# A hybrid decoder step on one core: a head loop rolled up again, a head's tail moved back to its own quad, and other slots for convolution and gate steps

## The chip, the cores and the metric

The kernel runs on 1 core of a Trainium2 chip. The metric is the device time of one execution in microseconds (us). A core has engines that each run an instruction stream of their own and meet through semaphores: TensorE (PE, matrix products; PEld is its weight load), VectorE (DVE), ScalarE (ACT), GpSimd (POOL) and SyncE (SP, which here issues the weight loads).

## The reference

Two decoder layers over 288 tokens (256 of a prompt, 8 samples of 4). In each layer

```
x += RMSNorm_post( W_out [ 4 mLSTM | 4 retention | 8 gated-DeltaNet heads ]( RMSNorm_pre(x) ) )
x += RMSNorm_post( squared-ReLU MLP( RMSNorm_pre(x) ) )
```

with D_MODEL 2048, D_FF 8192 and heads of 128. A gated-DeltaNet head does this:

```python
conv = sum(xc[:, w:w + T] * cw[w] for w in range(CONV_W))      # causal, over q, k and v
q3, k3, v3 = jnp.split(jax.nn.silu(conv), 3, axis=-1)
qg = _l2norm(heads(q3, H_C)) * HEAD_DIM ** -0.5
kg = _l2norm(heads(k3, H_C))
g = -jnp.exp(lp['gdn_A_log']) * jax.nn.softplus(ac + lp['gdn_dt_bias'])
beta = jax.nn.sigmoid(bcz)
...
A = jnp.where(strict, dec_in, 0.0) * bc[..., :, None] * jnp.einsum('bhid,bhjd->bhij', kc, kc)
sol = lax.linalg.triangular_solve(eye + A, rhs, left_side=True, lower=True, unit_diagonal=True)
...
yc = jax.nn.silu(gcz) * _head_norm(hc, lp['norm_gdn'], False)
```

All is float32.

## The kernel before

Everything is laid out as features on partitions and the 288 tokens in the free dimension. The large products go through one helper, `unit_part`: a unit is 128 output features, 16 chunks of the contraction, and for each chunk three products (high by high, high by low, low by high part of the float32 numbers; WH and WL are the weight's parts, HH and HL or UH and UL the activation's). A **quad** is four units, cut into 32 **slots**, t = 0 to 31, of two chunks, which is 6 products each. A layer has 52 quads: "first" (the projection of the first head's q, k, v and gate), then one quad for each head, which computes that head's mixer while PE runs the projection of the next head, four for the output projection and 32 for the MLP.

Weights come in pieces of four chunks: SP loads RAW, ACT copies it to WH (`hi_part`, piece (t + 1)/2 + 4 in odd slots, after what else it has in the slot), DVE makes WL = RAW - WH (`lo_part`, piece t//2 + 4 in odd slots). DVE evacuates a unit from PSUM at t = 7, 15, 23 and 31 (`evac`).

The order of the work is written out by hand: in each engine's block, `quad` goes through the slots and issues what is due in each, so a wait of an instruction holds up all behind it on its engine. `walk` issues the quads. Retention heads come first (4), then DeltaNet (8), then mLSTM (4). Before, all head quads are unrolled; output projection and MLP are loops (`Fori`) whose semaphore counts are register expressions.

Of a DeltaNet head, `gdn_front` runs in the quad before the head's own: for the three chunks c = 0, 1, 2 (q, k, v) from slot `CONV_SLOTS[c]` = 8, 16, 24: ACT copies into CB, DVE does the taps, ACT Exp at +`EXP_AFTER[c]`, DVE adds 1 a slot on, ACT Ln and Exp at +`LOG_AFTER[c]` (which is the sigmoid), DVE multiplies one slot later. For c = 0, 1 then follow the l2 norms: ACT Square, PE a product with ONES, ACT Ln and Exp, DVE the multiplication into QK2 (key and query), ACT a copy "spread" (KS4) of the key's sample tokens. In its own quad (`gdn_head`) the head computes AM at t = 3, the first step of the triangular inverse at t = 5 to 7 (`ROOT_SLOT`), five levels at t = 8 to 17 (two slots a level: PE products and a transposition, ACT copies the transposed inverse, DVE masks; then PE again, DVE subtracts), the states from t = 18 on, and the head norm at t = 27 to 31. At t = 24 PE makes u1, ACT copies it, and PE uses it at t = 26.

The end of a DeltaNet head is split on DVE: `gdn_tail` (one instruction, gain and scale) at t = 31, and `gdn_store` (times the gate, then the stores of UH and UL, the input of the output projection) at t = 4 of the next quad. For that the head lies in HHD_C and YY_C, which share the room of QKG, while retention and mLSTM heads use HHD = AM and YY = PM.

`gates` computes all heads' gates and decays: k = -1 is the quad "first", k = 0 the first retention quad. In layer 1, "first" runs units 0 and 1 side by side in t = 0 to 15.

## Time and profile before

| | |
|---|---|
| median of 3 runs | 3190.19 us (3188.08 to 3196.51) |
| the profiled execution | 3188.08 us, its span 3186.5 us |
| PE busy | 98% |
| DVE, ACT busy | 60%, 48% |
| mean granted TensorE clock | 0.994 of full speed |

The span is the time from the first to the last instruction of the profiled execution. A busy time is the union of an engine's instructions, and a matrix product's end is modelled, so products overlap in the timeline: what one costs is the distance of the starts. A line of the timeline has start, length, engine, line of the code, operation, output<-inputs and the number of instructions merged in it, and in brackets the idle time ahead of it with what ended that. Nearly all ACT instructions are issued from one helper and so have line L847; they are told apart by the tiles. Tiles that share the room of Y or AE show that name (the identity sum NX, the inverse TR and the copy of u1 are "Y"; ACC and EE of the convolution are "AE").

### The profile page before, as it was taken

Reading aid. Unit: us, or ns where it says so; the run is one execution under the profiler, and the core shown is the slowest. Engines: PE = TensorE matmul, PEld = TensorE weight load, DVE = VectorE, ACT = ScalarE, POOL = GpSimd, SP = SyncE. Lnnn points to the kernel's source line nnn. Section 1 sums busy time; section 2 is a strip of 40 time slices with the busy share of each in tenths; the row PEclk is TensorE's granted clock in tenths of the full one; section 3 lists DMA queues with packets and bytes.
Section 4 is the critical chain, followed back from the end, with each engine's and each line's share of the span. In section 5 each row is a group of like instructions: output and inputs, shape, how many; then the busy total and the mean of one; then the engine's idle time right before and its main releaser. Section 6 shows DMA issues by size and latency. Waiting matters only on the chain.

```text
span 3186.5 us, 68177 instructions
## 1 busy us (share of the span) xinstructions
PE 3107.7 (98%) x23264; PEld 3053.8 (96%) x23264; DVE 1923.8 (60%) x3926; ACT 1529.1 (48%) x3564; POOL 85.3 (3%) x163
## 2 busy tenths in 40 slices
PE   8999999999999999999999999999999999999997
PEld 7989999998999999999989999999989999999997
DVE  6677776656545545455576777766565455454555
ACT  5466676544433334333444777755353333343343
POOL 1100000000000000000001000000000000000000
PEclk9999999999999999999999999999999999999999
DMA  5544444553444444544435444455535444444444
GB/s 188 167 146 138 142 140 157 173 170 124 167 165 165 162 166 160 171 158 166 150 123 181 145 135 136 133 162 165 167 124 170 160 164 164 162 168 165 165 161 149
DMA packets 266378, 499.69 MB, mean 157 GB/s; under 512 B 34304, under 2 KB 39584, under 8 KB 266208
## 3 DMA queue, kind: packets, MB, share of 16 engines
q1 hardware_dynamic: 243360, 443.56, 42.3%
q0 software_dynamic: 14784, 51.05, 4.7%
q10 hardware_dynamic: 8064, 2.80, 0.3%
q8 instruction: 107, 1.75, 0.2%
q14 instruction: 63, 0.52, 0.1%
HBM read 475.30 MB, written 22.01 MB: 156 GB/s over the span
## 4 chain that ended last, share of the span: by engine, by line
PE 89%; DVE 5%; ACT 3%; issue 1%; DMA 1%; ACTq 0%; DVEq 0%; POOL 0%; SPq 0%; POOLq 0%
PE PU L499 78%; PE PABCD L499 5%; PE PF L499 3%; PE PE_ L499 2%; ACT Y L847 1%; DVE WL L1220 1%; ACT AE L847 1%; PE PABCD L502 1%; ACT WH L847 1%; DMA RAW<-in_w 1%; PE PE_ L502 1%; DVE AE L1577 1%; DVE Y L1234 1%; DVE X L1237 0%; DMA Z<-in_gw 0%
## 5 line engine op out<-in xcount | busy, mean ns | idle before, releaser
L499 PE MATMUL PU<-HH,WH 128*128 128x288 f32 x4096 | 1277.3, 312 | 7.2 <-DVE WL L1220 7.2
L847 ACT ACTIVATE WH<-RAW 128x512 fp32r<-128x512 f32 x1669 | 962.2, 620 | 581.9 <-PE PU L499 426.2
L499 PE MATMUL PU<-HL,WH 128*128 128x288 f32 x4096 | 1209.8, 295 | 0.0
L499 PE MATMUL PU<-HH,WL 128*128 128x288 f32 x4096 | 1206.0, 294 | 0.0
L1220 DVE TENSOR_TENSOR WL<-RAW,WH 128x512 fp32r<-128x512 f32 x1668 | 1075.3, 686 | 198.3 <-ACT WH L847 185.3
L499 PEld LDWEIGHTS PU<-HH,WH 128*128 128x128 f32 x4096 | 772.1, 189 | 21.2 <-issue 6.6
L499 PEld LDWEIGHTS PU<-HL,WH 128*128 128x128 f32 x4096 | 773.3, 189 | 6.1
L499 PEld LDWEIGHTS PU<-HH,WL 128*128 128x128 f32 x4096 | 772.6, 189 | 0.0
L499 PE MATMUL PU<-UH,WH 128*128 128x288 f32 x2560 | 759.0, 296 | 3.4 <-DVE UL L1380 1.9
L499 PE MATMUL PU<-UL,WH 128*128 128x288 f32 x2560 | 755.2, 295 | 0.0
L499 PE MATMUL PU<-UH,WL 128*128 128x288 f32 x2560 | 752.6, 294 | 0.0
L499 PEld LDWEIGHTS PU<-UH,WH 128*128 128x128 f32 x2560 | 479.7, 187 | 5.1 <-DVE UL L1380 2.4
L499 PEld LDWEIGHTS PU<-UH,WL 128*128 128x128 f32 x2560 | 482.2, 188 | 0.0
L499 PEld LDWEIGHTS PU<-UL,WH 128*128 128x128 f32 x2560 | 480.7, 188 | 0.1
L847 ACT ACTIVATE AE<-AE 128x312 f32<-128x312 f32 (+4 forms) x322 | 142.9, 447 | 501.4 <-DVE AE L1618 460.7
L1618 DVE SCALAR_TENSOR_TENSOR AE<-PU,S 128x288 f32<-128x288 f32 x128 | 58.5, 457 | 242.5 <-PE PU L499 235.9
L1635 DVE TENSOR_TENSOR Y<-Y,PU 128x288 f32 (+1 forms) x96 | 43.6, 454 | 261.3 <-PE PU L499 261.3
L847 ACT ACTIVATE AE<-Y 128x288 f32 (+1 forms) x64 | 28.4, 444 | 211.8 <-DVE Y L1635 122.4
L847 ACT ACTIVATE Y<-PE_ 128x256 f32<-128x256 f32 x96 | 36.9, 384 | 116.3 <-PE PE_ L502 107.4
L1662 DVE TENSOR_SCALAR UH<-AE 128x288 f32 (+1 forms) x128 | 39.7, 310 | 78.0 <-ACT AE L847 78.0
L499 PE MATMUL PABCD<-Y 32*128 32x256 f32 (+2 forms) x544 | 70.8, 346 | 16.2 <-ACT Y L847 10.0
L847 ACT ACTIVATE Y<-SIN,BC 128x128 f32<-128x128 f32 x256 | 86.3, 388 | 0.0
(246 smaller groups left out, 2248.8 us busy)
## 6 DMA issues: line engine op xcount, KB each, us to landing
RAW<-in_w SPq DMA_DIRECT2D x1669, 256.0 KB, 3.8
SIN<-in_sin POOLq DMA_DIRECT2D x32, 512.0 KB, 4.1
out_sout<-Y POOLq DMA_DIRECT2D x32, 512.0 KB, 5.6
BC<-gate_rows POOLq DMA_DIRECT2D x32, 304.0 KB, 4.4
AUX<-in_aux POOLq DMA_DIRECT2D x32, 152.0 KB, 3.1
X<-in_x SPq DMA_DIRECT2D x4, 576.0 KB, 8.6
out_y<-X SPq DMA_DIRECT2D x4, 576.0 KB, 2.8
out_sout<-SOUT ACTq DMA_DIRECT2D x32, 64.0 KB, 2.3
```

What stands on the lines that cost most here:

```text
L499: return nc.tensor.matmul(out, lhsT, rhs, start=start, stop=stop, skip_group_check=True)
L502: return nc.tensor.transpose(out, in_, IDENT)
L847: return nc.scalar.activation(out, in_, f, **kw)
L1220: tt(WL[s % 2][:, k], RAW[c][:], WH[s % 2][:, k].bitcast(F32), ALU.subtract).then_inc(sem("lo_ready"), 1)
L1234: stt(Y[:, c], Y[:, c], gain[:, c:c + 1], RS[:], ALU.mult, ALU.mult).then_inc(sem("y_scaled"), 1)
L1577: stt(ACC[:, c], CB[:, c, w:w + CO], tap, ACC[:, c], ALU.mult, ALU.add).then_inc(sem("gdn_taps"), 1)
L1618: stt(UPE[s % 2], psum, 0.0, S[:], ALU.max, ALU.mult).then_inc(sem("up_relu"), 1)
L1635: tt(yc, yc, psum, ALU.add).then_inc(sem("y_added"), 1)
L1662: ts(uh, UPT[s % 2], 1.0, None, ALU.mult).then_inc(sem("uh_ready"), 1)
```

## The change

1. `walk` issues the DeltaNet quads as a loop of three passes over two heads each, and the last two heads unrolled.
2. HHD_C and YY_C go; a DeltaNet head uses HHD and YY like the others. `gdn_store` and the argument `done` go: gating and both stores are done in `gdn_tail` at t = 31 of the head's own quad, through `finish_rest`, and `head_done` is signalled in `store_u` for all kinds of heads.
3. `LOG_AFTER` is (5, 5, 4) instead of (6, 6, 4); the Square of c = 0, 1 comes at +7 instead of +8. For c = 1 the product with ONES moves from t = 27 to 25, its Ln and Exp from 28 to 26, the multiplication into QK2 from 29 to 28, and the spread of the key from 30 to 29.
4. Gates: the steps in "first" move from t = 16, 17, 18, 20, 21, 22, 23 to 10, 11, 13, 18, 19, 20, 21. The three DVE steps at t = 25, 27, 29 move to t = 1, 2, 3 of the first retention quad, and the ACT step that reads their result from t = 6 to 18 there.

```diff
-EXP_AFTER, LOG_AFTER, TAPS_A_SLOT = (4, 4, 3), (6, 6, 4), (1, 1, 2)
+EXP_AFTER, LOG_AFTER, TAPS_A_SLOT = (4, 4, 3), (5, 5, 4), (1, 1, 2)
...
-        HHD_C, YY_C = QKG[:, 0], QKG[:, 1]
...
-                for h in range(H_C):
-                    after = gdn_head(h + 1) if h < H_C - 1 else None
-                    quad(q0 + 1 + H_B + h, "gdn", l, gdn_head(h), after, done=gdn_head(h - 1) if h else None)
+                def gdn_pair(i, last):
+                    for par in range(2):
+                        h = 2 * i + par
+                        after = None if last and par else gdn_head(h + 1, 1 - par, i + par)
+                        quad(q0 + 1 + H_B + h, "gdn", l, gdn_head(h, par, i), after)
+
+                with eng.Fori(0, H_C // 2 - 1) as i:
+                    gdn_pair(i, False)
+                gdn_pair(H_C // 2 - 1, True)
...
-                for c, slot in ((0, 20), (1, 27)):
+                for c, slot in ((0, 20), (1, 25)):
...
-                    if t == first + 8 and c < 2:
+                    if t == first + 7 and c < 2:
                         act.wait_ge(sem("gdn_qkv"), 6 * nk + 2 * c + 2)
                         fn(EE[:, c, 0:T], z[:, c], ACT.Square).then_inc(sem("gdn_squares"), 1)
-                for c, slot in ((0, 21), (1, 28)):
+                for c, slot in ((0, 21), (1, 26)):
...
-                if t == 30:
+                if t == 29:
                     act.wait_ge(sem("gdn_qk"), 2 * (nk + 1))
                     spread(KS4, QK2[:, 1], "k_spread")
...
-                    fn(HHD_C, PF[:, 0:T]).then_inc(sem("gdn_head"), 1)
+                    fn(HHD[:], PF[:, 0:T]).then_inc(sem("gdn_head"), 1)
...
                     .then_inc(sem("ul_ready"), 1)
+                dve.wait_ge(sem("ul_ready"), l * (NC_ * MLP_Q) + n + 1)
+                dve.sem_inc(sem("head_done"), 1)
...
             def gdn_tail(l, x):
                 n, nk, hk, par, pair = x
-                dve.wait_ge(sem("head_scale"), n + 1)
-                stt(YY_C, HHD_C, AUX[par][:, AUX_GAIN:AUX_GAIN + 1], GATE[:], ALU.mult, ALU.mult).then_inc(sem("y_head"), 1)
-                dve.wait_ge(sem("y_head"), n + 1)
-                dve.sem_inc(sem("head_done"), 1)
-
-            def gdn_store(l, x):
-                n, nk, hk, par, pair = x
-                tt(HHD_C, YY_C, Z[par][:, 3], ALU.mult).then_inc(sem("y_gated"), 1)
+                y = finish_rest(n, par, True)
                 dve.wait_ge(sem("y_gated"), silu_count(l, "gdn", hk))
-                store_u(n, l, chunk_of("gdn", hk), HHD_C)
+                store_u(n, l, chunk_of("gdn", hk), y)
...
-                for c, slot in ((0, 23), (1, 29)):
+                for c, slot in ((0, 23), (1, 28)):
...
                 for t in range(SLOTS):
                     mixer(t, kind, l, x)
-                    if done and t == 4:
-                        gdn_store(l, done)
```

## Rows read from the trace of the kernel before

**Rows 1.** The page's busy times by engine.

```profile
PE 3107.7 (98%) x23264; PEld 3053.8 (96%) x23264; DVE 1923.8 (60%) x3926; ACT 1529.1 (48%) x3564; POOL 85.3 (3%) x163
```

**Rows 2.** Waits of PE, whole span: us in total, times, longest.

```profile
PE PABCD L499 <- ACT Y L847: 10.0, 14, 0.7
```

**Rows 3.** Windows, an inner DeltaNet quad and layer 0's MLP: length, busy times.

```profile
279.98:322.17 42.19, 41.48 (x328) 40.37 (x328) 32.09 (x80) 30.10 (x90) 2.16 (x4) 1.00 0.45 139
777.54:1584.18 806.64, 806.62 (x6048) 806.38 (x6048) 427.90 (x776) 309.58 (x584) 0.00 (x0) 1.00 0.49 165
```

**Rows 4.** Timeline of PE, inner DeltaNet quad: t = 5, 15, 20, 26.

```profile
289.00 0.49 PE L502 MATMUL PABCD<-c_ident,PMS 128*128 128x128 f32 x3
...
303.76 0.61 PE L499 MATMUL PE_<-PMS,Y 128*128 128x128 f32 x4
...
310.80 0.65 PE L499 MATMUL PE_<-AE,ONES 128*128 128x288 f32 x2
...
317.37 0.49 PE L499 MATMUL PABCD<-Y 128*128 128x128 f32 x2 [0.71 <-ACT Y L847]
```

**Rows 5.** Timeline of ACT in the same quad: t = 13, 14, 21, 24.

```profile
300.86 0.61 ACT L847 ACTIVATE WH<-RAW 128x512 fp32r<-128x512 f32 x1
302.94 0.38 ACT L847 ACTIVATE Y<-PE_ 128x256 f32<-128x256 f32 x1 [1.47 <-PE PE_ L502]
303.22 0.95 ACT L847 ACTIVATE AE<-AE 128x312 f32<-128x312 f32 x2
...
314.00 0.62 ACT L847 ACTIVATE WH<-RAW 128x512 fp32r<-128x512 f32 x1
...
317.07 0.25 ACT L847 ACTIVATE Y<-PABCD 128x128 f32<-128x128 f32 x1
317.23 0.43 ACT L847 ACTIVATE AE<-Z 128x288 f32<-128x288 f32 x1
```

**Rows 6.** Timeline of DVE in the same quad: tail, start of the quad, t = 13.

```profile
284.59 0.52 DVE L1550 SCALAR_TENSOR_TENSOR QKG<-QKG,AUX,GATE 128x288 f32<-128x288 f32 x1
...
286.40 0.77 DVE L1496 SCALAR_TENSOR_TENSOR AM<-PABCD,CUR,Y 128x128 f32<-128x128 f32 x3 [0.39 <-ACT Y L847]
...
287.70 0.46 DVE L1500 TENSOR_TENSOR Y<-c_ident,PMS 128x288 f32<-128x288 f32 x1
...
289.11 0.45 DVE L1556 TENSOR_TENSOR QKG<-QKG,Z 128x288 f32<-128x288 f32 x1
289.59 0.31 DVE L1378 TENSOR_SCALAR UH<-QKG 128x288 fp32r<-128x288 f32 x1
289.94 0.46 DVE L1380 TENSOR_TENSOR UL<-QKG,UH 128x288 fp32r<-128x288 f32 x1
290.31 0.68 DVE L1220 TENSOR_TENSOR WL<-RAW,WH 128x512 fp32r<-128x512 f32 x1
...
302.20 0.32 DVE L1581 TENSOR_SCALAR AE<-AE 128x312 f32<-128x312 f32 x1
```

**Rows 7.** Timeline of PE, first DeltaNet quad of layer 0, t = 2.

```profile
199.51 0.83 PE L499 MATMUL PABCD<-Y 128*128 128x128 f32 x6 [1.95 <-DVE Y L1596]
```

**Rows 8.** A window of layer 0's gate steps, and PE's waits in both layers.

```profile
54.40:59.73 5.33, 4.62 (x33) 4.21 (x32) 5.06 (x18) 1.64 (x4) 0.00 (x0) 1.00 0.34 116
...
61.48 1.21 PE L499 MATMUL PABCD<-Z,c_rot 128*128 128x288 f32 x4 [1.29 <-issue]
...
1632.15 0.41 PE L499 MATMUL PU<-HH,WH 128*128 128x288 f32 x1 [2.15 <-DVE WL L1220]
```

**Rows 9.** Timeline of DVE in the MLP's loops.

```profile
964.20 2.50 DVE L1220 TENSOR_TENSOR WL<-RAW,WH 128x512 fp32r<-128x512 f32 x4 [0.23 <-ACT WH L847]
...
971.21 2.50 DVE L1220 TENSOR_TENSOR WL<-RAW,WH 128x512 fp32r<-128x512 f32 x4 [0.84 <-ACT WH L847]
...
977.28 0.31 DVE L1662 TENSOR_SCALAR UH<-AE 128x288 f32 x1 [0.62 <-ACT AE L847]
977.72 0.46 DVE L1664 TENSOR_TENSOR UL<-AE,UH 128x288 f32 x1
```

More of the change, by code:

```diff
@@ L258, in ret_head, with gdn_head @@
                     return n0 + k, l * H_B + k, k, k % 2, p0 + k // 2
-                def gdn_head(h):
-                    return n0 + H_B + h, l * H_C + h, h, h % 2, p0 + (H_B + h) // 2
+                def gdn_head(h, par, pair):
+                    return n0 + H_B + h, l * H_C + h, h, par, p0 + H_B // 2 + pair
                 if start:
@@ L267, in walk @@
                     quad(q0 + 1 + k, "ret", l, ret_head(k))
[L268 to L272 removed]
+                quad(q0 + H_B, "ret", l, ret_head(H_B - 1), gdn_head(0, 0, 0))
+                def gdn_pair(i, last):
[6 more added lines that the diff above has]
+                gdn_pair(H_C // 2 - 1, True)
                 for h in range(H_A - 1):
@@ L816, in mixer, with quad @@
                             linear_head(step, kind, x, last)
-            def quad(Q, kind, l, x, front=None, last_head=None, done=None):
+            def quad(Q, kind, l, x, front=None, last_head=None):
                 for t in range(SLOTS):
@@ L917, in gates @@
                     fn(GP[:, 1:2], GP[:, 1:2], ACT.Exp).then_inc(gate("rate", 0)[0], 1)
-                if k == -1 and t == 17:
+                if k == -1 and t == 11:
                     act.wait_ge(*gate("biased", l))
@@ L923, in gates @@
                     fn(GE[96:128], ZG[96:128], ACT.Exp, scale=-1.0).then_inc(gate("beta_exp", 0)[0], 1)
-                if k == -1 and t == 20:
+                if k == -1 and t == 18:
                     act.wait_ge(*gate("abs", l))
                     fn(GE, GE, ACT.Exp, scale=-1.0).then_inc(gate("sp_exp", 0)[0], 1)
-                if k == -1 and t == 22:
+                if k == -1 and t == 20:
                     act.wait_ge(*gate("rest", l))
                     fn(GT, GT, ACT.Ln).then_inc(gate("log", 0)[0], 1)
-                if k == 0 and t == 6:
+                if k == 0 and t == 18:
                     act.wait_ge(*gate("sums", l))
@@ L1162, in mixer, with quad @@
                     gates(t, -1 if kind == "first" else x[2], l)
-            def quad(Q, kind, l, x, front=None, last_head=None, done=None):
+            def quad(Q, kind, l, x, front=None, last_head=None):
                 for t in range(SLOTS):
@@ L1245, in gates @@
             def gates(t, k, l):
-                if k == -1 and t == 16:
+                if k == -1 and t == 10:
                     dve.wait_ge(sem("gate_in"), 16 * 3 * (l + 1))
@@ L1253, in gates @@
                     ts(ZG, ZG, GP[:, 0:1], None, ALU.add).then_inc(gate("biased", 0)[0], 1)
-                if k == -1 and t == 18:
+                if k == -1 and t == 13:
                     dve.wait_ge(*gate("tanh_exp", l))
@@ L1270, in gates @@
                     stt(GE, ZG, -1.0, ZG, ALU.mult, ALU.max).then_inc(gate("abs", 0)[0], 1)
-                if k == -1 and t == 21:
+                if k == -1 and t == 19:
                     dve.wait_ge(*gate("sp_exp", l))
@@ L1276, in gates @@
                     stt(CSUM, GT, -1.0, GE, ALU.add, ALU.subtract).then_inc(gate("rest", 0)[0], 1)
-                if k == -1 and t == 23:
+                if k == -1 and t == 21:
                     dve.wait_ge(*gate("log", l))
@@ L1285, in gates @@
                     ts(GT, GT, GP[:, 1:2], -1.0, ALU.mult, ALU.mult).then_inc(gate("decay", 0)[0], 1)
-                if k == -1 and t == 25:
+                if k == 0 and t == 1:
                     ts(EXTI[:, 1:EXT_P], GU[0:H_A, 0:SEQ], 1.0, None, ALU.mult).then_inc(gate("ext", 0)[0], 1)
@@ L1298, in gates @@
                     ts(ef[:, :, 1:], sview(GT[32:32 + H_A]), 1.0, None, ALU.mult).then_inc(gate("ext", 0)[0], 1)
-                if k == -1 and t == 27:
+                if k == 0 and t == 2:
                     dve.wait_ge(*gate("ext", l))
@@ L1305, in gates @@
                     nc.vector.tensor_tensor_scan(EXTM, EXTF, EXTI, 0.0, ALU.add, ALU.max).then_inc(gate("scan", 0)[0], 1)
-                if k == -1 and t == 29:
+                if k == 0 and t == 3:
                     em = EXTM[:, EXT_P:EXT].rearrange("p (b t) -> p b t", b=NB)
@@ L1676, in mixer, with quad @@
                     gate_weights(l + 1, t // 16)
-            def quad(Q, kind, l, x, front=None, last_head=None, done=None):
+            def quad(Q, kind, l, x, front=None, last_head=None):
                 for t in range(SLOTS):
                     mixer(t, kind, l, x)
-                    if done and t == 4:
-                        gdn_store(l, done)
                     if last_head:
@@ L1696, in quad @@
                             gdn_tail(l, x)
-                            if not front:
-                                gdn_store(l, x)
                         if kind in ("up", "up_first"):
```

3 lines of the change are left out of this document (removed).

## Prediction

> **What bounds the kernel now.** First the page's busy times: TensorE (PE) is busy 98% of the span [rows 1], so the end moves only by what is added to or taken from PE's own idle time, wherever that idle time lies. The list of waits for PE says how little there is: 14 waits of 0.7 us for ScalarE (ACT), one in each DeltaNet quad but the last of a layer, which makes 10.0 us [rows 2]. Then two stretches side by side [rows 3]: in the MLP PE has no gap over 6048 products, 806.64 / 6048 = 0.1334 us each, so 6 of them (one slot) take 0.80 us. An inner DeltaNet quad takes 42.19 us with PE busy 41.48. Last, the timelines of the three engines in that quad [rows 4 to 6]. VectorE (DVE) and ACT have 10 and 12 us of slack there, but each runs its program in order, and PE takes a result from them in nearly every slot. So a moved instruction is judged by what stands behind it in its own queue and by when PE reaches the slot that needs that. There are 14 inner quads of this kind (7 a layer, heads 0 to 6), so 0.1 us in each is 1.4 us.
>
> I number slots t = 0 to 31 in a quad. An instruction's own length overlaps the next one's start by about 0.1 us: ACT's copy of 0.38 is followed after 0.28 [rows 5].
>
> **LOG_AFTER 6 to 5, chunk 0.** Before, ACT at t = 13 only splits weight piece 11, and takes the sigmoid's Ln and Exp at t = 14 behind the copy of the turned inverse (copy at 302.94, Ln and Exp at 303.22) [rows 5]. Now they stand at t = 13, ahead of piece 11 and of the copy. Ln waits for DVE's sum of the same slot, which starts at 302.20 and lasts 0.32, so it is done at 302.52 [rows 6]: ACT can't start before 302.56. Ln and Exp take 0.95 less the overlap, 0.86, to 303.42; piece 11 0.52, to 303.94; the copy 0.38, to 304.32. PE wants that copy at 303.76 [rows 4]. It then waits to 304.36: 0.60 us a quad, 14 x 0.60 = **+8.4**. Nothing earlier in the quad can absorb it: DVE's sum stands behind a result of PE from this very level. If the copy got ahead it would be 0; if none of the pair and the piece (1.4 us) were covered it would be 1.4. I take 0.6, since every term is a row.
>
> **Chunk 1: squares at t = 23, sums at t = 25.** ACT's order from 314.00 to 317.07 holds the same work as before (piece, states, Ln and Exp, states, piece) plus the Square, 0.43 less the overlap = 0.33, which stood behind the copy of u1 (317.07, then 317.23) and now stands ahead of piece 16 and of it [rows 5]. Piece 16 would have started 0.52 before 317.07, at 316.55; the Square now starts there and ends at 316.95, and the copy of u1 starts at about 317.4 instead of 317.07. PE reaches t = 25 near 315.8 (u1 product plus 6 products after 314.7, two slots before 317.37 less its 0.71 wait) and now has to wait there, at the end of t = 25, until 317.0; the sums cost 0.5 (0.65 less the overlap [rows 4]), slot 26 costs 0.8, and the next DeltaNet product comes at 318.3 instead of 317.37. That is +0.93, and the wait of 0.71 is gone inside it; the sums no longer come at t = 27, -0.5, and a short wait behind them goes too, -0.1. I take +0.35 a quad, 14 x 0.35 = **+4.9**. Bounds: -0.7 (the whole wait goes) and +0.9 (the sums are no relief).
>
> **The tail.** Before, DVE ends a quad with one instruction (284.59) and does the gating and the two stores at t = 4 of the next quad, 289.11 to 290.31, which is 1.20 us [rows 6]; ACT's spread one slot earlier puts a weight piece 0.2 later in front of them. Now the 1.2 us stand ahead of piece 4 and of AM at 286.40 [rows 6], which waited 0.4 for ACT anyway. So AM comes about 1.1 later, and the identity sum that starts at 287.70 and ends at 288.16 ends near 289.3 [rows 6]. PE turns the root at 289.00 [rows 4]: 0.84 of slack, so 0.3 us late. But PE is itself 0.35 later by the chunk 1 step while DVE's and ACT's backlog at the quad's end isn't. The larger of the two counts, not both: **0** here, and 0.3 a quad (4 us) if the chunk 1 step costs nothing. At t = 4 the room that the stores leave helps nobody, DVE waits for PE there. The head_done signal is 1.2 us later; its readers (parameter loads, ACT's gate at t = 6) aren't due by then. Giving AM and PM to the head is free: PE last reads them at t = 17, ACT writes at t = 27.
>
> **The first DeltaNet quad of a layer.** PE waits 1.95 us at 199.51 for the normalised key [rows 7], which ACT and DVE finish after chunk 2. The new slots (26, 28, 29) put chunk 1 ahead of chunk 2, and by the same bookkeeping the key and its spread are ready 1.4 us earlier. The root of that quad then waits for ACT's decays, which come 0.8 to 0.9 earlier. I take -0.9 a layer, **-1.8**; bounds 0 and -3.9. The chunk 0 step costs nothing in the quad before it, where PE asks ACT for nothing at t = 15.
>
> **Gates.** The stretch 54.40 to 59.73 is 5.06 us of DVE work, of which 4.2 are the copies and scans that move from t = 25 to 29 of "first" to t = 1 to 3 of the next quad [rows 8]. In layer 0 PE waits 1.29 at 61.48 because DVE's last evacuation is late. Now the earlier gate steps (t = 10, 13) fall into idle time of DVE and the evacuation is on time; in exchange the 4.2 us push the rotation (2.1 us) that PE needs at slot 8. Counting from unit 3's end at 55.7: evacuation, 1.3, a piece 0.6, scans 1.4, 1.9, a piece 0.6, rotation 2.1, spread 0.3 gives 65.0, against 61.48 + 0.8 + 30 x 0.133 = 66.3 to 66.5 before: -1.4. In layer 1 the reciprocal block of 4 us moves from before piece 13 (PE waits 2.15 at 1632.15 [rows 8]) to before pieces 10 and 11, where it costs 3.1 plus 0.3; the same later chain leaves -0.6. Sum **-2.0**; bounds -6 (all such waits go) and +3 (only layer 1's new one shows).
>
> **The loop.** Heads 0 to 5 become three passes of a loop over two heads; only the last two stay unrolled. PE itself pays nothing if the MLP is a guide: its quads are loops with register waits in every slot and show no gap [rows 3]. On DVE there is a price: where a quad ends the loop, the next weight piece starts 0.84 after the evacuation instead of 0.23, so 0.6 an edge; and UH to UL, with a register in the wait and the address, leaves 977.72 - (977.28 + 0.31) = 0.13 [rows 9] where the unrolled pair leaves 289.94 - (289.59 + 0.31) = 0.04 [rows 6]. The four small CUR copies, the two stores and the tail chain all have such operands and lie on the path to the root. After the tail has used the root's slack this shows: I take 0.2 in each of 12 looped quads and 0.4 for each of 6 edges, **+4.8**; bounds 0 and 14 (1 us a quad plus the edges).
> The Trainium skill, Perfetto Trace Analysis, section Sequencer Loop, says that a sequencer pushes engine instructions into a queue where they wait for their semaphores, while it executes control instructions itself. By that rule alone register work would hide behind the queued instructions, the loop term would be 0 and the time about 3200; the MLP rows agree for PE, and not quite for DVE.
>
> **Sum.** 8.4 + 4.9 + 0 - 1.8 - 2.0 + 4.8 = +14.3. The profiled run took 3188.1 (span 3186.5), so 3202.4; the median of the three runs shown is 2.1 above it: 3204.
>
> **Rivals.**
> Close to no change, 3182 to 3199: the waits at t = 15 and t = 25 overlap with each other's engine slack, or the copy hides half, and the gains (-3.8) stand: +14.3 - 4.8 - 4.2 = +5, 3195. For it: PE's own delay gives DVE and ACT time at the following slots. Against: at t = 16 and 17 everybody waits for PE, so that a delay at 15 is passed on whole. 0.29.
> Faster: the one wait of 0.7 in each inner quad goes, because ACT, with chunk 1's chain done earlier, reaches the copy of u1 in time: 14 x -0.7 = -10, with the gains -14, 3176. It decides if the Square and the sigmoid pair are both ahead of PE's t = 25, that is if ACT is 1.2 us earlier at 316 than above, and if the chunk 0 wait doesn't exist. Against: the same work is ahead of the copy plus the Square. 0.08.
> Much slower: each register wait costs DVE and ACT 0.1 us in sequence. With 80 and 90 instructions a quad that fills most of their 10 and 12 us of idle time, and PE waits some 3 us a quad: 12 x 3 = 36 on top, 3240. For it: row UH to UL. Against: operations of 0.4 us and more cover it in the MLP. 0.08.
> The forecast, 3199 to 3222, centre 3204: 0.55.
>
> **How the numbers follow.** About 0.3% (9.6 us) can be told from no change: below 3180.6 is faster, above 3199.8 slower. The forecast's case reaches just below 3199.8 (0.01 of it). Slower 0.55 + 0.08 - 0.01 = 0.62, same 0.30, faster 0.08. The range leaves out the faster case and the lowest of the same case, and the much slower one: 3187 to 3226.
>
> **What would show it.** A PE wait of 0.6 for ACT at t = 15 of every inner quad; the 0.7 wait at t = 26 replaced by one of 1.2 at t = 25 ahead of the ONES product; quads of 43.1 to 43.5 us against 42.19; the wait at 199.51 cut to about 0.5; the wait at 61.48 gone and one of about 1 us at slot 8; a new wait of 3 us in layer 1's first quad; DVE gaps of 0.6 every second DeltaNet quad. I am wrong if the copy of the turned inverse is in time at t = 15, if ACT's backlog at t = 24 is shorter than before, or if looped quads differ from unrolled ones by over a microsecond.

## The result, and the profile after

The changed kernel takes 3248.99 us (median of 4 runs, 3242.07 to 3252.81) against 3190.39 us (median of 4 runs, 3188.08 to 3196.51) for the kernel before: ratio 1.0178, 95% interval 1.0155 to 1.0201, or +58.6 us. The forecast was 3204 us with a range of 3187 to 3226. The sign is right, the size is not.

The profiled run of after took 3252.01 us with a span of 3250.5, 64.0 above the span before. The helper lines move: PE's products are L504 and L507, ACT's helper is L852, DVE's `lo_part` is L1225. First the page's busy times of after, for [rows 1].

```profile
PE 3127.6 (96%) x23264; PEld 3065.0 (94%) x23264; DVE 1926.4 (59%) x3926; ACT 1531.8 (47%) x3564; POOL 85.3 (3%) x163
```

The instructions are the same in number and nearly in busy time on every engine. PE is 20 us busier, in part because the granted clock is lower in and after quads with a long stop (0.97 and 0.96, below); the rest of the 64 us is idle time. PE's waits of after (engine, what, for whom: us in total, times, longest) answer to [rows 2]:

```profile
PE PABCD L507 <- DVE Y L1505: 28.3, 16, 6.8
...
PE PABCD L507 <- ACT Y L852: 15.2, 9, 3.6
PE PE_ L504 <- ACT AE L852: 10.9, 14, 0.8
...
PE PE_ L504 <- ACT Y L852: 7.3, 14, 0.5
```

The last two are the waits that the prediction expected at t = 25 (14 of 0.8) and t = 15 (14 of 0.5). The first two were not expected: long waits at the **root**, the first product of the triangular inverse (`ROOT_SLOT`, PABCD<-c_ident,PMS), and at the product ahead of it. Windows of after from root to root, in answer to [rows 3]: a looped quad at the start of the loop, a looped quad with a jump back in it, the one after it, the last (unrolled) one, and layer 0's MLP.

```profile
205.37:250.02 44.65, 42.30 (x326) 40.42 (x327) 32.31 (x80) 30.98 (x92) 2.16 (x4) 1.00 0.39 127
250.02:300.88 50.86, 43.63 (x326) 41.59 (x327) 32.37 (x80) 29.36 (x87) 2.16 (x4) 0.97 0.42 129
300.88:346.90 46.02, 43.70 (x326) 41.98 (x327) 32.29 (x80) 30.97 (x92) 2.16 (x4) 0.96 0.36 115
487.50:531.49 43.99, 42.11 (x326) 40.40 (x327) 32.24 (x80) 30.14 (x89) 2.15 (x4) 1.00 0.42 131
808.92:1615.58 806.66, 806.63 (x6048) 806.40 (x6048) 428.32 (x776) 310.68 (x584) 0.00 (x0) 1.00 0.50 165
```

The MLP is unchanged (806.66 against 806.64). The distance from the first root to the eighth is 326.1 us in layer 0 and 326.5 in layer 1, against 295.5 and 295.6 before: +61.5 of the 64.0. The other 2.5 lie ahead of the first roots (+1.0 and +1.9) and in the rest (-0.4).

What happens at a jump back is in three timelines of after: ACT, DVE (layer 1, where it is DVE's turn) and PE.

```profile
392.09 0.31 ACT L852 ACTIVATE Y<-Z 128x128 f32<-128x128 f32 x1 [5.33 <-issue]
...
394.54 0.44 ACT L852 ACTIVATE Y<-Y 128x288 f32<-128x288 f32 x1 [1.34 <-issue]
```

```profile
1911.61 0.69 DVE L1225 TENSOR_TENSOR WL<-RAW,WH 128x512 fp32r<-128x512 f32 x1 [6.20 <-issue]
```

```profile
392.54 0.52 PE L507 MATMUL PABCD<-c_ident,Y 128*128 128x128 f32 x3 [3.57 <-ACT Y L852]
...
396.89 0.90 PE L507 MATMUL PABCD<-c_ident,PMS 128*128 128x128 f32 x3 [2.51 <-DVE Y L1505]
...
1914.02 0.69 PE L507 MATMUL PABCD<-c_ident,PMS 128*128 128x128 f32 x2 [6.78 <-DVE Y L1505]
```

"issue" says that the engine waited for no semaphore the profile shows. In layer 0 ACT stands still at the first instruction of the loop's body, for 4.5 us at the first jump (and 3.0 more a few instructions later) and for 5.3 and 1.3 at the second, which is shown. In layer 1 it is DVE, for 6.2 and 5.5. The slack at the root is under a microsecond, so PE takes nearly all of it. The profile's table of the DMA queues also has queues that bring in instructions. In a window around a jump it shows more packets of them: from 286 to 300 us

```profile
q14 instruction: 4, 0.03, 0.7%
```

where the same window of the kernel before has one packet on q14 and one on another such queue, q8. So an engine that jumps back appears to have to fetch the body again. That is a reading; the experiments test it.

### The profile page after: what moved, and what is told of

Its sections match the earlier page's. It is cut to its first block, busy times and chain, and to the rows that moved or that the text cites. A ratio compares the mean times of both kernels' runs of the same rounds, so it can differ in the third digit from the quotient of the medians.

```text
span 3250.5 us, 69571 instructions
## 1 busy us (share of the span) xinstructions
PE 3127.6 (96%) x23264; PEld 3065.0 (94%) x23264; DVE 1926.4 (59%) x3926; ACT 1531.8 (47%) x3564; POOL 85.3 (3%) x163
## 4 chain that ended last, share of the span: by engine, by line
PE 79%; DVE 8%; ACT 6%; issue 4%; DMA 2%; DVEq 0%; ACTq 0%; POOL 0%; SPq 0%; POOLq 0%
PE PU L504 71%; PE PABCD L504 4%; ACT Y L852 2%; PE PE_ L504 2%; DVE WL L1225 2%; ACT AE L852 2%; PE PF L504 2%; DMA RAW<-in_w 1%; ACT WH L852 1%; PE PABCD L507 1%; DVE Y L1396 1%; DVE AE L1575 1%; PE PE_ L507 0%; DVE AM L1501 0%; DVE PMS L1373 0%
## 5 line engine op out<-in xcount | busy, mean ns | idle before, releaser
L504 PE MATMUL PU<-HH,WH 128*128 128x288 f32 x4096 | 1282.6, 313 | 7.7 <-DVE WL L1225 7.6
L852 ACT ACTIVATE WH<-RAW 128x512 fp32r<-128x512 f32 x1669 | 963.5, 620 | 581.9 <-PE PU L504 426.2
L504 PE MATMUL PU<-HL,WH 128*128 128x288 f32 x4096 | 1213.6, 296 | 0.0
L504 PE MATMUL PU<-HH,WL 128*128 128x288 f32 x4096 | 1209.9, 295 | 0.0
L1225 DVE TENSOR_TENSOR WL<-RAW,WH 128x512 fp32r<-128x512 f32 x1668 | 1074.5, 686 | 219.0 <-ACT WH L852 194.4
L504 PEld LDWEIGHTS PU<-HH,WH 128*128 128x128 f32 x4096 | 775.5, 189 | 25.8 <-issue 10.3
L504 PEld LDWEIGHTS PU<-HL,WH 128*128 128x128 f32 x4096 | 776.1, 189 | 6.1
L504 PEld LDWEIGHTS PU<-HH,WL 128*128 128x128 f32 x4096 | 775.6, 189 | 0.0
L504 PE MATMUL PU<-UH,WH 128*128 128x288 f32 x2560 | 759.6, 297 | 2.8 <-DVE UL L1385 1.9
L504 PE MATMUL PU<-UL,WH 128*128 128x288 f32 x2560 | 755.9, 295 | 0.0
L504 PE MATMUL PU<-UH,WL 128*128 128x288 f32 x2560 | 753.5, 294 | 0.0
L504 PEld LDWEIGHTS PU<-UH,WH 128*128 128x128 f32 x2560 | 480.2, 188 | 4.5 <-DVE UL L1385 2.4
L504 PEld LDWEIGHTS PU<-UH,WL 128*128 128x128 f32 x2560 | 482.5, 188 | 0.0
L504 PEld LDWEIGHTS PU<-UL,WH 128*128 128x128 f32 x2560 | 480.6, 188 | 0.1
L852 ACT ACTIVATE AE<-AE 128x288 f32<-128x288 f32 (+4 forms) x322 | 143.1, 447 | 517.3 <-DVE AE L1616 456.1
L852 ACT ACTIVATE AE<-Y 128x288 f32 (+1 forms) x64 | 28.4, 444 | 217.0 <-DVE Y L1633 123.0
L852 ACT ACTIVATE Y<-PE_ 128x256 f32<-128x256 f32 x96 | 36.6, 381 | 106.3 <-PE PE_ L507 91.1
L852 ACT ACTIVATE Y<-SIN,BC 128x128 f32<-128x128 f32 x256 | 85.0, 388 | 0.0
L1575 DVE SCALAR_TENSOR_TENSOR AE<-CB,AUX,AE 128x312 f32<-128x312 f32 x144 | 77.7, 539 | 2.3
```

The lines of the kernel that those rows point to most:

```text
L504: return nc.tensor.matmul(out, lhsT, rhs, start=start, stop=stop, skip_group_check=True)
L852: return nc.scalar.activation(out, in_, f, **kw)
L1225: tt(WL[s % 2][:, k], RAW[c][:], WH[s % 2][:, k].bitcast(F32), ALU.subtract).then_inc(sem("lo_ready"), 1)
L1575: stt(ACC[:, c], CB[:, c, w:w + CO], tap, ACC[:, c], ALU.mult, ALU.add).then_inc(sem("gdn_taps"), 1)
```

## The experiments

Each comparison is with runs of the kernel before on the same chip, whose medians were 3190.98, 3191.38, 3193.01 and 3192.65 us in the four groups. In most of them the clearest measure isn't the total but the distance from a layer's first root to its eighth: 7 quads. Where their code is that of before they took 295.4 to 295.6 us in every profile; with the changed code written out on all engines or looped on PE alone 308.0 to 309.3. Ahead of them the scatter is larger: PE's product for the first retention head's rotation (PABCD<-Z,c_rot) starts between 59.7 and 61.8 us in the nine kernels whose code up to there is that of before, and from the fourth rotation to the first root it takes 42.2 to 45.7 us where that code is unchanged.

| kernel | median us | ratio, 95% interval | roots 1 to 8, layer 0 / 1 |
|---|---|---|---|
| before | 3190.39 | | 295.5 / 295.6 |
| b_chunk0 | 3200.90 | 1.0030 [1.0018, 1.0043] | 300.1 / 300.1 |
| b_chunk1 | 3198.44 | 1.0025 [1.0015, 1.0035] | 300.2 / 300.3 |
| b_tail | 3191.55 | 1.0002 [0.9993, 1.0012] | 296.1 / 296.6 |
| b_c1_tail | 3205.76 | 1.0037 [1.0023, 1.0050] | 303.1 / 303.3 |
| b_gates | 3193.26 | 1.0007 [0.9997, 1.0016] | 295.6 / 295.6 |
| b_loop | 3209.73 | 1.0056 [1.0039, 1.0073] | 298.0 / 309.7 |
| a_unrolled | 3213.82 | 1.0065 [1.0049, 1.0082] | 308.0 / 309.3 |
| a_pe_looped | 3211.11 | 1.0061 [1.0045, 1.0076] | 308.0 / 308.1 |
| a_act_unrolled | 3232.84 | 1.0126 [1.0109, 1.0143] | 311.0 / 326.2 |
| a_dve_unrolled | 3232.75 | 1.0126 [1.0110, 1.0143] | 325.7 / 309.9 |
| a_pad_act64 | 3236.62 | 1.0140 [1.0125, 1.0156] | 311.8 / 326.7 |
| a_pad64 | 3231.19 | 1.0111 [1.0095, 1.0126] | 321.4 / 312.2 |
| a_pad128 | 3257.78 | 1.0204 [1.0188, 1.0220] | 327.1 / 326.2 |
| after | 3248.99 | 1.0178 [1.0155, 1.0201] | 326.1 / 326.5 |

### One part at a time, on the kernel before

**b_chunk0**: only `LOG_AFTER[0]`.

```diff
-EXP_AFTER, LOG_AFTER, TAPS_A_SLOT = (4, 4, 3), (6, 6, 4), (1, 1, 2)
+EXP_AFTER, LOG_AFTER, TAPS_A_SLOT = (4, 4, 3), (5, 6, 4), (1, 1, 2)
```

> Before, with LOG_AFTER[0] = 5 alone (chunk 0's Ln and Exp one slot earlier). Queue order theory: ACT waits for DVE's sum of the same slot, piece 11 and the copy of the turned inverse stand behind, PE waits 0.5 to 0.6 us at t = 15 in each of 14 quads and nothing gives it back: +7 to +8 us. Rival (slack theory: such a wait is absorbed by the wait of 0.7 us at t = 26): 0 to +2 us, and the wait at t = 26 shrinks.

Quads are 42.87 us, +0.69. PE waits of b_chunk0:

```profile
PE PABCD L499 <- ACT Y L847: 10.0, 14, 0.7
...
PE PE_ L499 <- ACT Y L847: 7.3, 14, 0.5
```

The old wait [rows 2] stays and a new one of 0.5 at t = 15 comes with it. Compared product by product with a quad of before, nothing differs up to t = 14, and everything after t = 15 is 0.69 later: a delay there is passed on whole.

**b_chunk1**: only chunk 1's slots (Square +7, product 25, Ln and Exp 26, QK2 28, spread 29, `LOG_AFTER[1]` 5).

> Before, with chunk 1's slots alone (LOG_AFTER[1] = 5, Square +7, sums at 25, their Ln and Exp at 26, QK2 at 28, spread at 29). Queue order theory: PE waits 0.8 at t = 25 instead of 0.7 at t = 26, +0.4 a quad; and chunk 2's Exp, now behind chunk 1's Ln and Exp on ACT, comes 0.9 later, DVE's end of the quad with it by 0.7. With the tail short the root has 0.8 us of slack for that, so +0.4 x 14 less 1 to 3 us in the first DeltaNet quads: +3 to +6 us, and no wait for the root. Rival (the order itself lengthens the quad by more, as the 44.46 us quads would need if the tail were innocent): +14 us or more with a wait of 0.9 for the root.

Quads are 42.88 us, +0.70. PE waits of b_chunk1:

```profile
PE PE_ L499 <- ACT AE L847: 11.0, 14, 0.8
```

The wait moves from t = 26 to 25 as forecast. Product by product against before: +0.28 already at t = 6 (a weight piece and the store at t = 4 still stand in front of DVE's mask step there, and DVE now comes to them later), another +0.3 by t = 24, +1.35 at t = 26 and back to +0.74 after t = 27, where the sums of chunk 1 no longer stand. The forecast had all but the first two.

**b_tail**: only the tail (change 2), still unrolled.

```diff
-                stt(YY_C, HHD_C, AUX[par][:, AUX_GAIN:AUX_GAIN + 1], GATE[:], ALU.mult, ALU.mult).then_inc(sem("y_head"), 1)
...
+                y = finish_rest(n, par, True)
                 dve.wait_ge(sem("y_gated"), silu_count(l, "gdn", hk))
-                store_u(n, l, chunk_of("gdn", hk), HHD_C)
+                store_u(n, l, chunk_of("gdn", hk), y)
```

> Before, with the tail alone (gating and both stores at t = 31, nothing at t = 4 of the next quad), heads unrolled, all slots as before. 1.2 us more on DVE ahead of AM, against 0.84 us of slack: a wait of 0.3 to 0.4 for the root in 14 to 16 quads, +4 to +6 us. Rival 1 (the wait of 1.1 us seen in the changed kernel is the tail's alone): +15 to +17 us. Rival 2 (the slack covers all): 0.

Quads of 42.31, +0.13, no change in the total, where a wait of 0.3 to 0.4 was expected: the root's slack of 0.84 and the 0.39 for which AM had waited for ACT anyway [rows 6] take up the 1.2 us. AM no longer waits here, and the identity sum ends at 289.14, 0.05 ahead of the root at 289.19.

**b_c1_tail**: b_chunk1 and b_tail together.

> The kernel before with chunk 1's earlier slots and the new tail, nothing else. Theory (they interact: chunk 1 holds up VectorE's sums of the third chunk, the tail then puts its steps in front of the values the next root needs): DeltaNet quads of 43.2 to 43.5 us, VectorE's new wait at the root 0.3 to 0.6 us, 3204 to 3208 us. Rival (they add up, 7.5 and 0.6 us as measured alone): quads of 42.9 to 43.0 us, no wait at the root, 3198.5 us.

Quads of 43.27, +1.09, where the parts alone give 0.70 + 0.13. PE waits of b_c1_tail now have the root's:

```profile
PE PE_ L498 <- ACT AE L846: 11.0, 14, 0.8
...
PE PABCD L501 <- DVE Y L1499: 7.8, 16, 0.8
```

So the two share one reserve, the slack ahead of the root. In b_chunk1 alone it is already cut to 0.48: the sum ends at 287.00 and the root starts at 287.48.

```profile
286.54 0.46 DVE L1500 TENSOR_TENSOR Y<-c_ident,PMS 128x288 f32<-128x288 f32 x1
```

DVE at the end of a quad of after, up to the sum NX that the root waits for, shows who uses it up:

```profile
340.60 0.69 DVE L1225 TENSOR_TENSOR WL<-RAW,WH 128x512 fp32r<-128x512 f32 x1 [1.23 <-ACT WH L852]
...
342.09 0.52 DVE L1373 SCALAR_TENSOR_TENSOR PMS<-AM,AUX,GATE 128x288 f32<-128x288 f32 x1 [0.15 <-DVE Z L1608]
342.65 0.46 DVE L1377 TENSOR_TENSOR AM<-PMS,Z 128x288 f32<-128x288 f32 x1
343.25 0.31 DVE L1383 TENSOR_SCALAR UH<-AM 128x288 f32 x1
343.68 0.46 DVE L1385 TENSOR_TENSOR UL<-AM,UH 128x288 f32 x1
344.49 0.69 DVE L1225 TENSOR_TENSOR WL<-RAW,WH 128x512 fp32r<-128x512 f32 x1 [0.35 <-DVE UL L1385]
345.10 0.76 DVE L1501 SCALAR_TENSOR_TENSOR AM<-PABCD,CUR,Y 128x128 f32<-128x128 f32 x3
...
346.39 0.46 DVE L1505 TENSOR_TENSOR Y<-c_ident,PMS 128x288 f32<-128x288 f32 x1
```

The last line ends at 346.85 and the root starts at 346.90. From 342.09 on DVE has no gap but those between and behind the stores: the 1.2 us of the stores are in the chain. The chain also begins late, because the weight piece at 340.60 waited 1.23 us for ACT. The same piece waits 1.03 in before and 1.23 in b_chunk1 and b_c1_tail. Measured from PE's products at t = 0 of the next quad (284.61, 283.19, 285.54), it starts 1.51 us ahead of them in before (283.10), but 1.05 in b_chunk1 (282.14) and 0.99 in b_c1_tail (284.55). And with chunk 0's step, 0.69 + 1.09 = 1.78, this is the whole of what a_unrolled shows (below: 43.97 against 42.19).

**b_gates**: only change 4.

> Before, with the new slots of the gates alone. As forecast: wait of 1.3 at layer 0's rotation gone, a wait of about 1 at slot 8 instead, -1.4; layer 1 a new wait of 3 us in the first quad, -0.6 in sum: -2 us. Rival (the scans moved to the retention quad make every later step of it late too): +2 to +5.

The total shows nothing for certain (+0.07%, interval -0.03 to +0.16%). The traces show it from one retention head's rotation to the next. In layer 1 the first two lie 35.9 us apart against 34.1; it is 34.0 to 34.2 in all nine kernels with the old slots and 35.6 to 36.5 in all nine with the new ones. Up to the fourth rotation, from the start of the layer's norm, it is 156.0 against 153.3 us, but other waits scatter there: the old slots give 153.3 to 155.3, the new ones 154.8 to 156.7, which is 1.8 more on average. PE of b_gates, the first in layer 0:

```profile
65.89 0.52 PE L502 MATMUL PABCD<-c_ident,Y 128*128 128x128 f32 x3 [2.08 <-ACT Y L847]
...
1630.22 0.61 PE L499 MATMUL PU<-HH,WH 128*128 128x288 f32 x1 [3.17 <-DVE WL L1220]
...
1651.37 0.52 PE L502 MATMUL PABCD<-c_ident,Y 128*128 128x128 f32 x3 [1.62 <-ACT Y L847]
```

The wait of about 3 us in layer 1 came as forecast. The waits at the rotation [rows 8] are gone, also as forecast, but new ones of 1.6 to 2.1 us stand a slot or two later, for ACT's copy of what DVE makes after the rotation. That is about +1.8 us in layer 1. In layer 0 the first rotation comes earlier (58.7 us against 59.7 to 61.8), and the second follows 37.9 us later instead of 34.1; the sum of the two can't be told from the scatter of the start.

**b_loop**: only the loop, over heads 1 to 6 in three passes.

```diff
+                quad(q0 + 1 + H_B, "gdn", l, gdn_head(0), gdn_head(1))
+                with eng.Fori(0, H_C // 2 - 1) as i:
+                    h = 2 * i + 1
+                    quad(q0 + 1 + H_B + h, "gdn", l, gdn_head(h, 1, i), gdn_head(h + 1, 0, i + 1), done=gdn_head(h - 1, 0, i))
+                    h = 2 * i + 2
+                    quad(q0 + 1 + H_B + h, "gdn", l, gdn_head(h, 0, i + 1), gdn_head(h + 1, 1, i + 1), done=gdn_head(h - 1, 1, i))
+                h = H_C - 1
+                quad(q0 + 1 + H_B + h, "gdn", l, gdn_head(h), None, done=gdn_head(h - 1))
```

> Before, with the loop alone: head 0, then three passes over two heads (1 and 2, 3 and 4, 5 and 6), then head 7; tail and slots as before. Two jumps back in each layer. Theory that an engine finds no instructions after a jump back over a long body: 4 jumps x 5 to 7 us of ACT or DVE idle put down to issue, +20 to +27 us, and the other looped quads as long as unrolled ones (42.2 us). Rival (register expressions in every wait make each looped quad slower): quads of 42.5 to 43.5 us, +4 to +15, and nothing special at the jumps. What was forecast: +5 (0.2 a looped quad, 0.4 a jump).

+0.56%. Looped quads are 42.4 to 42.7 us. In layer 0 both jumps back are free of a stall. In layer 1 the quads with a jump are 3.8 and 4.0 us longer than the same ones of layer 0, and the quads after them another 1.7 and 2.0. The theory of the jumps and its rival each had a part: two of the four jumps stall, and looped quads without a stall are 0.2 to 0.5 us longer than unrolled ones. Here both engines stand still at it, ACT and DVE of b_loop:

```profile
1922.68 0.31 ACT L854 ACTIVATE Y<-Z 128x128 f32<-128x128 f32 x1 [3.76 <-issue]
```

```profile
1923.02 0.69 DVE L1227 TENSOR_TENSOR WL<-RAW,WH 128x512 fp32r<-128x512 f32 x1 [4.29 <-issue]
```

The same code, run for layer 0 and for layer 1 from two places in the program, stalls in one and not in the other.

### Taking the loop out of the changed kernel

**a_unrolled**: the changed kernel, the three passes written out on all engines.

```diff
-                with eng.Fori(0, H_C // 2 - 1) as i:
+                for i in range(H_C // 2 - 1):
                     gdn_pair(i, False)
```

> The changed kernel with the DeltaNet heads unrolled on every engine, all else as changed. Theory that the loop costs most of what was missed: quads as the last, unrolled one of the changed kernel, 43.99 us (+1.8 on 14), no jump, no gap put down to issue: 3188 + 25 less 2 to 5 for gates and first quads, so 3208 to 3213, 35 to 40 us under the changed kernel. Rival (the slots and the tail explain the miss, the loop does not): 3235 or more.

1.0065 against 1.0178: the loop costs about 35 of the 58.6 us. Quads are 43.97 us and no "issue" gap is left.

**a_act_unrolled** and **a_dve_unrolled**: the loop written out on ACT alone, and on DVE alone.

> The changed kernel with the heads unrolled on ACT alone; PE, DVE still loop. If each engine pays for its own jumps: layer 0's two jumps, where ACT stood idle for issue, lose their 6 us each, layer 1's two, where DVE did, keep theirs: 3235 +/- 5. If the price depends on where the loop lies in the engine's program, DVE's program is unchanged here, so its two gaps of 5.5 to 6.2 stay in layer 1 and none comes in layer 0. Rival (a jump costs the same whichever engine makes it, for instance through the order of DMAs): 3247, no change.

> The changed kernel with the heads unrolled on DVE alone; PE and ACT still loop. Mirror of the run before: ACT's gaps of 4.5 and 5.3 stay in layer 0, DVE's gaps in layer 1 go, and with them the register work of the tail on DVE (0.5 us a looped quad): 3247 - 14 - 6 = 3227 +/- 5. Rival: 3247.

With ACT unrolled, layer 0 falls from 326.1 to 311.0 us and layer 1 stays at 326.2, where DVE still has this:

```profile
1896.01 0.69 DVE L1229 TENSOR_TENSOR WL<-RAW,WH 128x512 fp32r<-128x512 f32 x1 [6.20 <-issue]
```

With DVE unrolled it is layer 1 that falls (309.9) and ACT that stalls in layer 0:

```profile
291.64 0.31 ACT L856 ACTIVATE Y<-Z 128x128 f32<-128x128 f32 x1 [4.27 <-issue]
```

So each layer has one culprit, and each engine's jump stalls in one layer and not in the other. The total with DVE unrolled is 5.7 us above the expected 3227. The expectation let 6 us of register work go with DVE's loop; about 2 went in layer 1 (309.9 against the 311.8 to 312.2 of a looped layer without a stall, below) and 0.5 in layer 0 (325.7 against 326.1).

**a_pe_looped**: ACT and DVE unrolled, the other engines looped.

```diff
+                if eng is nc.scalar or eng is nc.vector:
+                    for i in range(H_C // 2 - 1):
+                        gdn_pair(i, False)
+                else:
+                    with eng.Fori(0, H_C // 2 - 1) as i:
+                        gdn_pair(i, False)
```

> The changed kernel with the DeltaNet heads unrolled on ScalarE and VectorE and looped on the other engines. Theory (the loop's cost lies in ScalarE's and VectorE's jumps and registers; TensorE's jump and its registers are covered): looped quads as the unrolled ones, 43.97 us, 3214 us. Rival (half a microsecond a looped quad is TensorE's own register work): quads of 44.3 to 44.5 us in the looped part, 3218 to 3221 us, with no issue gap on ScalarE or VectorE either way.

308.0 and 308.1 us, quads of 43.97: PE's, POOL's and SP's loop costs nothing. Everything the loop costs comes from ACT and DVE. (a_unrolled has 309.3 in layer 1 because of its first quad there, 45.43 us with a wait of 0.99 for ACT that a_pe_looped doesn't have.)

### Moving the code without changing it

**a_pad64**, **a_pad128**, **a_pad_act64**: nothing but increments of an unused semaphore ahead of all work, 64 on ACT and DVE, 128 on both, 64 on ACT alone.

```diff
             act.sem_inc(sem("head_log"), 1)
+            for _ in range(64):
+                act.sem_inc(sem("act_passes"), 1)
             act.wait_ge(sem("ones_set"), 1)
```

> The changed kernel with 64 increments of an unused semaphore put at the very start of ScalarE's and of VectorE's program and nothing else: only the place at which the later code lies moves. Theory (the jump back over the two quads stalls whichever engine's code lies badly, a matter of place): the stall of some 5 us may move to the other engine, appear on both or fall away, so the time lands anywhere between about 3214 us (no stall) and 3250 us, and the layer in which ScalarE or VectorE idles for issue changes. Rival (the stall belongs to an engine's own work or to the data it waits for): 3249 us, ScalarE idle 4.5 to 5.3 us in the first layer, VectorE 5.5 to 6.2 us in the second, unchanged.

> The changed kernel with 128 increments of an unused semaphore at the start of ScalarE's and of VectorE's program. Theory (each engine's stall at a jump back hangs on where its own code lies): another pattern of stalls than with 0 (ScalarE 4.5 to 5.3 us in layer 0, VectorE 5.5 to 6.2 us in layer 1) and with 64 (VectorE 3.5 us in layer 0 alone), so any time from 3215 to 3250 us and not both patterns of before. Rival (the 64 removed a coincidence between the two engines and more padding changes nothing): 3231 us with the pattern of 64.

> The changed kernel with 64 increments of an unused semaphore at the start of ScalarE's program alone. Theory (each engine's stall depends on its own placement): ScalarE's stalls in layer 0 go as they did with both padded, VectorE's of 5.5 to 6.2 us in layer 1 stay as in the changed kernel, and layer 0 is free of any: 3233 us. Rival (the engines' fetches hang together, by a shared queue or by who comes first): VectorE's gap shows in layer 0 as with both padded, or layer 1 comes free: 3215 or 3245 us and more.

a_pad64: layer 1 is free of stalls and in layer 0 it is now DVE, for less:

```profile
292.43 0.69 DVE L1227 TENSOR_TENSOR WL<-RAW,WH 128x512 fp32r<-128x512 f32 x1 [3.52 <-issue]
...
386.01 0.69 DVE L1227 TENSOR_TENSOR WL<-RAW,WH 128x512 fp32r<-128x512 f32 x1 [3.47 <-issue]
```

a_pad128: both stalls are back, ACT in layer 0 and DVE in layer 1. The expectation was a pattern unlike both earlier ones, and its rival the pattern of 64; neither came.

```profile
299.08 0.31 ACT L852 ACTIVATE Y<-Z 128x128 f32<-128x128 f32 x1 [5.36 <-issue]
```

```profile
1917.11 0.69 DVE L1227 TENSOR_TENSOR WL<-RAW,WH 128x512 fp32r<-128x512 f32 x1 [6.08 <-issue]
```

a_pad_act64 is the sharpest of the three. If each engine's stall hangs on its own placement alone, ACT's go as with both padded, DVE's stay where the changed kernel has them, and layer 0 is free. So it is: 311.8 and 326.7 us, and DVE of a_pad_act64 has

```profile
1893.96 0.69 DVE L1227 TENSOR_TENSOR WL<-RAW,WH 128x512 fp32r<-128x512 f32 x1 [6.47 <-issue]
```

The expected 3233 us came out as 3236.6. The increments themselves take time at the start (DVE's first weight piece waits 7.0 us for issue with 64 and 13.0 with 128), which is largely hidden; the distances between roots are free of it.

This run and a_pad64 are also a control for the packets. From root to root over the second jump of layer 0, after has

```profile
q14 instruction: 4, 0.03, 0.2%
```

and a_pad_act64 (335.32 to 380.19 us), which runs the same loops without a stall, has no packet of any instruction queue there. Nor has a_pad64 at the second jump of layer 1 (1947.61 to 1992.49), nor b_loop at that of layer 0. A quad without a loop has 0 to 3 packets on q14, so its code comes in as it runs. At these jumps nothing comes in, and nothing stalls; at every jump that stalls, 3 to 8 packets come. That is the strongest evidence for the reading above.

Two more conclusions. The same work takes 633.6 us (a_pad64) or 653.3 us (a_pad128) in the two layers' seven quads, 0.6% of the kernel, through placement alone. And a loop without a stall costs 311.8 - 308.0 = 3.8 us a layer, 0.5 in each of 6 looped quads and 0.45 at each of 2 jumps.

**b_mlp_body**: in the kernel before, the MLP's inner loops written out on ACT and DVE, so that the outer loop, which jumps back once a layer, has a body of 8 quads.

```diff
+                    if eng is nc.scalar or eng is nc.vector:
+                        for j in range(NC_ // 4):
+                            quad(base + 8 + 8 * q + j, "up", l, (q + 1, j))
+                        for j in range(NC_ // 4):
+                            quad(base + 12 + 8 * q + j, "down", l, (q + 1, j))
```

> The kernel before with the inner loops of the MLP written out on ScalarE and VectorE alone (8 quads to a pass, where the outer loop jumps back once). Theory (a jump back costs nothing over a short body and an idle of 4 to 6 us over a long one): the outer loop's jumps now show issue gaps on one of the two engines and packets of the instruction queue near them; TensorE feels them only by what is left of the 2 to 4 us these engines run ahead, so 3190 to 3230 us. Rival (the stall comes of the DeltaNet quads' own contents, not of the body's length): no issue gap over 1 us in the MLP, 3190 us.

The kernel before has no "issue" gap in its MLP. This one has one in each layer, at the jump back, on DVE:

```profile
1179.43 2.50 DVE L1226 TENSOR_TENSOR WL<-RAW,WH 128x512 fp32r<-128x512 f32 x4 [3.23 <-issue]
```

Between 1105 and 1250 us, around that jump, it has 4 packets on q14, where the kernel before has none on any instruction queue. That kernel's outer loop makes the same jump, but its body is the code of two quads, with inner loops. PE takes nothing of the stall (MLP 806.64 us, total 3191.03, ratio 0.9994 [0.9985, 1.0003]), because DVE is ahead by more than that. So a stall comes with a long body, not with what the DeltaNet quads contain, and it costs time only where slack is short. Counted in DVE instructions of the profile, two MLP quads are 49, eight are 194 (776 in 32 quads), and two DeltaNet quads are 160.

### Versions that might have been faster

**n_decay**: ACT's state decays moved so that u1's copy is in time for the wait of 0.7 [rows 2].

```diff
-                if t in (22, 23, 25, 26):
-                    i = (22, 23, 25, 26).index(t)
+                decays = (22, 24, 25, 26)
+                if t in decays and t != 24:
+                    i = decays.index(t)
...
+                    decay_states(n, par, aux_count("gdn", x), range(2, 4))
```

> The kernel before with ScalarE's four pairs of state decays at slots 22, 24 (behind the copy of u1), 25 and 26 in place of 22, 23, 25 and 26. Theory (the 0.7 us wait of TensorE at slot 26 is for ScalarE's Exp of the norm's key, which lies behind a pair of decays and u1): that wait goes, 14 times 0.5 to 0.7, so 3181 to 3184 us. Rival (it only moves to the next value ScalarE owes, at slot 27 or 28): 3190 us, with the same sum of waits in a quad.

The theory fell: ratio 0.9999 [0.9990, 1.0008], quads 42.2. ACT's wait is gone, and PE of n_decay waits for DVE instead:

```profile
PE PABCD L499 <- DVE SOUT L1543: 7.5, 14, 0.5
```

**n_first**: chunk 1's earlier slots for head 0's front alone, in the form `27 if hk else 25`.

> The kernel before with chunk 1's earlier slots in the front of DeltaNet head 0 alone, which runs beside the last retention head; all other fronts keep the slots they had. Theory (that front's key is what holds up the first DeltaNet quad, and the 0.7 us a quad that the earlier slots cost belongs to the DeltaNet quads): the first root about 2.6 us earlier in layer 0 and as much in layer 1, quads at 42.2, so 3185 to 3187 us. Rival (the gain goes again at the next wait): 3190 us.

Ratio 0.9992 [0.9983, 1.0001]: not told from no change. From the fourth retention head's rotation to the first root it takes 41.4 us against 42.4 (layer 1: 41.6 against 42.35), so 1.7 us in all are there. The 2.6 us that the expectation starts from, read in b_chunk1's first root, were mostly the scatter of the start.

## Why the prediction was wrong, step by step

**Chunk 0**: +0.60 a quad forecast, +0.69 measured, and the wait is where it was put. Right.

**Chunk 1**: +0.35 forecast, +0.70 measured. The wait moves from t = 26 to 25 and the sums leave t = 27 as described; missed are 0.28 at t = 6 and 0.3 by t = 24, which came of DVE and ACT being later too.

**The tail**: the step said that PE is 0.35 later by chunk 1 while DVE's and ACT's backlog at the quad's end isn't, so that "the larger of the two counts, not both". That is false. Chunk 1's earlier slots hold up the same chain: the weight piece that it begins with comes 0.46 us later against PE, and the slack is cut from 0.84 to 0.48. The two use up the same reserve, and together give 1.09 a quad where the parts measured 0.70 and 0.13: 0.26 a quad beyond their sum, some 2 us a layer.

**The first DeltaNet quad**: -0.9 a layer forecast. The wait of 1.95 [rows 7] is 0.44 at 200.01 in after, as described. From the fourth rotation to the root it takes 41.4 to 42.1 us with the new slots of chunk 1 and 42.4 in before, 0.2 to 1.0 less; other kernels with the old slots scatter up to 45.7. Right in its course; the size is borne out only roughly.

**Gates**: -2.0 forecast, about +1.8 in layer 1 alone and no gain seen in layer 0. The step followed the waits that go and the one in layer 1 that comes, and stopped at the rotation. The two instructions behind it, on DVE and then ACT, were what came late next.

**The loop**: +4.8 forecast, some 35 measured. Two terms. The loop where no jump stalls (register work and ends of passes, on ACT and DVE): 3.8 us a layer, 7.7 in all, for 4.8 forecast; that was under the bound of 14. The jump back: forecast 0.4 us an edge from the MLP rows [rows 9], and measured about 7 us for each of four (a layer with a stall at its two jumps takes 326.1 us, one without 311.8). The MLP rows couldn't carry this. Their inner loops repeat one quad, and b_mlp_body shows a stall in the same place as soon as the body is long. So the step that failed is the one that took the price of an edge from a loop with a short body and applied it to a body of two DeltaNet quads, and the bound above came from the same rows.

The sum, by roots and for both layers: slots and tail 25 (308.0 - 295.5 = 12.5 a layer), the loop without stalls 7.7 (311.8 - 308.0), stalls 28.6 (326.1 - 311.8), all that lies ahead of the first roots, gates included, 2.9, rest -0.4: 64 us, the difference of the spans. The 2.9 is no larger than the scatter of those stretches; the first three terms are well above it.

The rival "much slower" (3240 us, 0.08) came closest in time for another reason: it had a price on each register wait, 3 us a quad, and that price is 0.5.

The Trainium skill has the mechanism, in Runtime: NRT & Kernel Launch, section Instruction fetch mechanics: a sequencer fetches its instructions in order in blocks, and a taken branch to a target outside the two blocks it holds must wait for a fetch. The traces agree on ACT and DVE: idle for "issue" at the body's first instruction, 3 to 8 packets of instructions in each quad with a stall and none in the three looped ones that were looked at without a stall, no stall with a short body, and a pattern that changes when the code is moved by 64 increments. The block's size and what the 3.2 to 6.5 us consist of are not shown here. The rule that the prediction weighed instead (the Trainium skill, Perfetto Trace Analysis, section Sequencer Loop) begins with reading the next instruction and gives the order in which instructions are handed on. By it the prediction worked out a loop term of 0 as the other possibility; the measured 35 us decide against using it for a jump.

## What to carry to other kernels

Price a loop by its jump back before its registers: if the body is long on an engine whose results are wanted within a microsecond, count some 3 to 7 us of idle and 1 to 2 us of slower products after it for each jump that stalls, and look for "issue" in front of the body's first instruction and for packets of the instruction queues beside it. An edge measured on a short loop says nothing about a long one. And when two edits lean on the same slack, cost them together: each looked free or half as dear alone.

## What the runs showed of the hardware

- A jump back stalled ACT for 3.8 to 5.4 us (often with a second gap of 1.3 to 3.0 within the next few instructions) and DVE for 3.2 to 6.5 us, or not at all, by where the code lies: 64 increments ahead of everything moved it from ACT to DVE in layer 0 and took it away in layer 1; 128 brought the first pattern back.
- PE's own jump over more than 600 products was free in a_pe_looped, where it can be seen by itself. Queue q8, which has 3 packets in a quad of a_unrolled (291.77 to 335.74 us), has none in the same quad of a_pe_looped. That PE kept the body it had read is an inference from this.
- A jump back that stalled nobody brought no instruction packets: none in the quads around the second jump in a_pad_act64's layer 0, a_pad64's layer 1 and b_loop's layer 0, against 3 to 7 where the second jump stalled.
- After a stall PE pays again: in the quads that follow in after and a_pad64 the mean granted clock is 0.94 to 0.96 of full speed, so most of it at the upper level of 2.4 GHz and a part at 1.2, and the quads are 46.0 to 47.0 us long, where a looped quad without a stall ahead takes 44.4 to 44.9.
- Executions of the same code differ by some 2 us at the first rotation (59.7 to 61.8 us) and by up to 3.5 us from the fourth rotation to the first root, but by only 0.3 us over the seven unchanged DeltaNet quads (295.4 to 295.6). So small effects are read from distances, and a distance is good only where it repeats.
